# Two 64-row experts last, kept in SBUF and added in PSUM to a residual begun there

### What does this kernel compute?

```python
h2 = rms_norm(x, norm2_g) * (1 + sc2) + sh2
x  = x + g2 * grouped_moe(h2, ...)        # 16 experts, top 2 per token, d_ff 512
y  = rms_norm(x, final_g)
# grouped_moe: hid = silu(t @ w_gate) * (t @ w_up);  y = (hid * gate) @ w_down, summed over a token's two experts
# rms_norm(x, g) = x * rsqrt(mean(x * x) + EPS) * g
```

### What does the change do?

- `VISIT` ends in places 14, 5, 4, 10, 11, 15 instead of 14, 4, 10, 11, 15, 5: the last two experts have 64 rows.
- The results of both stay in `yo`. The one-hot matrix holds one of them in its lower 64 columns and the other in its upper 64; it is transposed in two parts, beside the second and the third expert, into `picks`.
- For the first three token tiles, identity matmuls put the residual into PSUM and add the first kept expert, in between the last expert's matmuls; the gathered rows and the last expert follow in the same banks, and ScalarE and VectorE read the final norm's input from PSUM. VectorE first adds the two gathered rows of tiles 0, 1 and 3 to each other.
- GpSimd's first two pairs of gathers wait for the last up and down weights, and for the down projection of the expert before the last.
- Both norms' scale and EPS go into ScalarE's Square and Sqrt; the last token tile of the second norm, and all of the final norm, are squared by halves of the columns. The last tile is stored in two halves.

```diff
-VISIT = [0, 1, 12, 2, 6, 7, 13, 3, 8, 9, 14, 4, 10, 11, 15, 5]
+VISIT = [0, 1, 12, 2, 6, 7, 13, 3, 8, 9, 14, 5, 4, 10, 11, 15]
+KEPT = 2
...
 # ScalarE
-            sc.activation(junk2, x[:, i, :], ACT.Square, accum_out=ss[:, 0, i:i + 1]).then_inc(S["ssq2_ready"], 1)
-            act.wait_ge(S["ms2_ready"], i + 1)
-            sc.activation(ss[:, 1, i:i + 1], ss[:, 0, i:i + 1], ACT.Sqrt).then_inc(S["sqrt2_ready"], 1)
+        def mean_root_halves(i, to, rows, half_done, parts, summed, rooted):
+            part = st[:, 2, i:i + 1]
+            half_done()
+            link(sc.activation(to[:, 0:512], rows[0], ACT.Square, scale=D ** -0.5, accum_out=part))
+            link(sc.activation(part, part, ACT.Identity, bias=K("eps")))
+            parts()
+            sc.activation(to[:, 512:D], rows[1], ACT.Square, scale=D ** -0.5,
+                          accum_out=ss[:, 0, i:i + 1]).then_inc(summed, 1)
+            act.wait_ge(summed, i + 1)
+            sc.activation(ss[:, 1, i:i + 1], ss[:, 0, i:i + 1], ACT.Sqrt, bias=part).then_inc(rooted, 1)
...
 # VectorE, the end
+        def finished(c):
+            inverse(c)
+            dve.wait_ge(S["rms3_ready"], c + 1)
+            for hf in range(2):
+                cols = slice(512 * hf, 512 * hf + 512)
+                rows = bank[sumbank[c][hf]][:, :] if c < BEGUN else x[:, c, cols]
+                ins = v.scalar_tensor_tensor(fy[:, c, 1, cols], rows, ss[:, 2, c:c + 1], bc[:, 2, cols], ALU.mult, ALU.mult)
+                if c == TT - 1 or hf:
+                    ins.then_inc(S["out_ready"], 1)
+        def paired(c):
+            dve.wait_ge(fy_in[c], 32)
+            v.tensor_tensor(fy[:, c, 0, :], fy[:, c, 0, :], fy[:, c, 1, :], ALU.add).then_inc(S["pair_ready"], 1)
+        def added(c):
             for hf in range(2):
                 dve.wait_ge(S["sum_ready"], 2 * c + hf + 1)
                 cols = slice(512 * hf, 512 * hf + 512)
+                v.tensor_tensor(x[:, c, cols], x[:, c, cols], bank[sumbank[c][hf]][:, :], ALU.add).then_inc(S["x2_ready"], 1)
+        paired(0)
+        paired(1)
+        finished(0)
+        paired(3)
+        finished(1)
+        finished(2)
+        added(3)
+        dve.wait_ge(fy_in[4], 32)
+        for k in range(2):
+            link(v.tensor_tensor(x[:, 4, :], x[:, 4, :], fy[:, 4, k, :], ALU.add))
+        finished(3)
+        added(4)
+        finished(4)
...
 # GpSimd
         pool.wait_ge(S["moe_stored"], 1)
+        pool.wait_ge(S["y_full"], 2 * (NE - 1))
         for c in range(TT):
+            if c < 2:
+                pool.wait_ge(w_odd[1 + c], 16 * (NE // 2) + 16)
             for k in range(2):
                 g.indirect_dma_start(fy[:, c, k, :], None, t["yd"],
...
 # TensorE
+        def chosen(c, hf, b, start, stop):
+            half = slice(64 * hf, 64 * hf + 64)
+            return mm(bank[sumbank[c][hf]][:, :], picks[b][half, c * P:(c + 1) * P], yo[half, b, 0:512],
+                      start=start, stop=stop)
+        def begin_sum(c):
+            pe.wait_ge(S["y_left"], NE - 1)
+            pe.wait_ge(S["y_right"], NE - 1)
+            for hf in range(2):
+                mm(bank[sumbank[c][hf]][:, :], ident, x[:, c, 512 * hf:512 * hf + 512], start=True, stop=False)
+            for hf in range(2):
+                chosen(c, hf, 0, False, False)
...
                 gate_up_small(bank[2], w, rows)
+                if turn(i, b) == NE - 1:
+                    begin_sum(0)
                 gate_up_small(bank[3], weights(i, b, 1), rows)
...
+            if turn(i, b) == NE - 1:
+                begin_sum(1)
+                pe.wait_ge(S["hidT_evac_a"], smalls(NE - 1))
+                pe.wait_ge(S["hidT_evac_d"], smalls(NE - 1))
+                begin_sum(2)
+                wd = weights(i, b, 2)
...
         for c in range(TT):
-            if c >= FIRST:
+            if c in PAIRED:
+                pe.wait_ge(S["pair_ready"], PAIRED.index(c) + 1)
+            elif c < BEGUN:
                 pe.wait_ge(fy_in[c], 32)
+            if c == 0 or c == BEGUN:
+                pe.wait_ge(S["y_left"], NE)
+                pe.wait_ge(S["y_right"], NE)
...
+            gathered = 1 if c in PAIRED else 2 if c < BEGUN else 0
+            for q in range(gathered):
+                for hf in range(2):
+                    mm(bank[sumbank[c][hf]][:, :], ident, fy[:, c, q, 512 * hf:512 * hf + 512],
+                       start=c >= BEGUN and q == 0, stop=False)
+            if c >= BEGUN:
+                for hf in range(2):
+                    chosen(c, hf, 0, gathered == 0, False)
             for hf in range(2):
+                chosen(c, hf, 1, False, True).then_inc(S["sum_ready"], 1)
```

More of the change, by code:

```diff
@@ L75 @@
 WTILE = VISIT.index(WIDE)
-FIRST = 3
+BEGUN = 3
+PAIRED = [0, 1, 3]
 RING = 6
 CW = [("ident", P), ("tri", P), ("ones", P), ("iota", P), ("tok", TT), ("tie", 16),
-      ("edge", 32), ("invw", 2), ("mask", 3 * 256), ("thr", 8), ("fold", 16), ("caps", NE - 2)]
+      ("edge", 32), ("invw", 2), ("mask", 3 * 256), ("thr", 8), ("fold", 16), ("caps", NE - 2), ("eps", 1)]
 CO, _o = {}, 0
@@ L129, in shape_constants @@
     put("caps", np.array([c + EXTRA * (q == WIDE) for q, c in enumerate(CAP)][2:])[None, :])
+    put("eps", EPS)
     gq, qc = p // 64, p % 64 // 8
@@ L325, in build @@
     scale = re[:, 4096:5120]
-    ylast = ra[:, 3072:4096]
+    sumbank = [(0, 1), (2, 3), (6, 7), (4, 5), (0, 1)]
+    yover = [ra[:, 3072:4096], rb[:, 12288:13312]]
+    picks = [rb[:, 13568:13568 + NTOK], picked]
     pa_, pb_ = ra[:, 4096:4416], ra[:, 4416:4736]
@@ L333, in build @@
         act_ready bm_ready smax_done pv_done spread_ready mixed_ready o_free expc_done mrow_out kcache_out vcache_out
-        ssq2_ready ms2_ready sqrt2_ready hn_ready h2_ready h2_last tiles_hot rows_hot route_ready ridx_ready oi_ready
+        ssq2_ready sqrt2_ready hn_ready h2_ready h2_last tiles_hot rows_hot route_ready ridx_ready oi_ready
         xt_full xt_evac_a xt_evac_d gu_full silu_done hid_done hidT_full hidT_evac_a hidT_evac_d y_full y_left y_right bcend_in
-        sel_ready sel_full sel_evac_a sel_evac_d tab_ready scale_ready sum_ready x2_ready ssq3_ready ms3_ready sqrt3_ready rms3_ready out_ready out_done
+        sel_ready sel_full sel_evac_a sel_evac_d tab_ready scale_ready sum_ready pair_ready x2_ready ssq3_ready sqrt3_ready rms3_ready out_ready out_done
         more_in more_xt more_xt_evac more_y more_y_evac more_out
@@ L384, in ge, with over_tiles @@
             eng.wait_ge(S[s] if isinstance(s, str) else s, n)
-    def over_tiles(eng, body, over_body=None, ahead=None):
+    def over_tiles(eng, body, over_body=None, ahead=None, after=None):
         for n in range(NE):
@@ L405, in over_tiles @@
                         eng.nop()
+            if after:
+                after()
     def turn(i, b):
@@ L419, in pieces @@
     def pieces(n):
-        return 0 if n == NE - 1 else {P: 1, 96: 6, 64: 2}[held(cap(n))]
+        return 0 if n >= NE - KEPT else {P: 1, 96: 6, 64: 2}[held(cap(n))]
     def small(n):
@@ L481, in _ @@
                              cuts[11].unsqueeze(1).to_broadcast([P, MAXOV + 1, D])).then_inc(S["zeros_out"], 16)
-                sp.dma_start(t["yd"][VISIT[-1] * P:(VISIT[-1] + 1) * P, :], cuts[11]).then_inc(S["zeros_out"], 16)
+                for q in VISIT[-KEPT:]:
+                    sp.dma_start(t["yd"][q * P:q * P + 64, :], cuts[11][0:64, :]).then_inc(S["zeros_out"], 16)
                 for c in (96, 64):
@@ L526, in store @@
                 row = place(tile) * P if isinstance(tile, int) else tile * P
-                sp.dma_start(t["yd"][bass.ds(row, P), :], yo[:, b, :]).then_inc(y_out[b], 16)
+                rows = yo[:, b, :] if isinstance(tile, int) and tile < NE else yover[b]
+                sp.dma_start(t["yd"][bass.ds(row, P), :], rows).then_inc(y_out[b], 16)
                 if isinstance(tile, int) and tile == WTILE:
@@ L572, in _ @@
                 load_more(b, NE - 2 + b, b)
-            if b == 0:
-                store(b, NE - 2)
         def over_pair(i):
@@ L593, in _ @@
         sp.sem_inc(S["moe_stored"], 1)
-        for c in range(TT):
+        for c in range(TT - 1):
             sp.wait_ge(S["out_ready"], c + 1)
[L597 to L601, removed]
+            sp.dma_start(t["y_sample"][0, c * P:(c + 1) * P], fy[:, c, 1, :]).then_inc(S["out_done"], 16)
+        for hf in range(2):
+            cols = slice(512 * hf, 512 * hf + 512)
+            sp.wait_ge(S["out_ready"], TT + hf)
+            sp.dma_start(t["y_prompt"][0, :, cols], fy[:, TT - 1, 1, cols]).then_inc(S["out_done"], 16)
+        sp.wait_ge(S["out_done"], 16 * (TT + 1))
     @block.scalar
@@ L770, in aT @@
             evac(mT[:, 0:4, i * P:(i + 1) * P], b[:, :].rearrange("p (m n) -> p m n", m=4))
-        act.wait_ge(S["zeros_out"], 16 * 4)
+        act.wait_ge(S["zeros_out"], 16 * (3 + KEPT))
         for j in range(STEPS):
@@ L796, in rms2 @@
         def rms2(i):
+            if i == TT - 1:
```

(102 more changed lines are left out.)

### Where does the old version spend its time?

One profiled execution on the slowest core, in us unless ns is written; L12 is line 12 of the kernel. 1 busy time (PEld: TensorE's weight loads), 2 busy tenths in 40 slices (PEclk: granted clock), 3 DMA queues, 4 the chain that ended last, 5 costly groups with the idle time before them and its releaser, 6 DMA issues.

```text
span 690.3 us, 13770 instructions
## 1 busy us (share of the span) xinstructions
PE 648.1 (94%) x5890; PEld 436.9 (63%) x5890; DVE 260.8 (38%) x546; ACT 136.7 (20%) x313; POOL 157.3 (23%) x183
## 2 busy tenths in 40 slices
PE   3899999999999999999989999999999989998875
PEld 2657546556446776544579795967687758755832
DVE  5310099910035884232368612022112111212176
ACT  6112200111146774211131010000010001001112
POOL 6127940810024541041104301000000000000050
PEclk9999999999999999999999999999999999999997
DMA  9996860606967303094196998979999999999783
GB/s 324 387 310 115 251 244 1 244 0 271 314 229 306 123 2 124 0 347 171 45 380 241 347 370 300 389 279 371 392 395 353 398 382 377 399 385 422 298 312 147
DMA packets 50736, 185.47 MB, mean 269 GB/s; under 512 B 7504, under 2 KB 9961, under 8 KB 46320
## 3 DMA queue, kind: packets, MB, share of 16 engines
q1 hardware_dynamic: 43408, 163.18, 63.6%
q0 software_dynamic: 7152, 21.32, 9.9%
q10 hardware_dynamic: 112, 0.04, 0.0%
HBM read 162.28 MB, written 22.31 MB: 267 GB/s over the span
## 4 chain that ended last, share of the span: by engine, by line
PE 85%; DMA 9%; issue 2%; DVE 1%; ACT 1%; POOL 1%; SPq 1%; POOLq 0%; ACTq 0%; DVEq 0%
PE bank L1955 17%; PE bank L1653 12%; PE bank L1778 10%; PE bank L1973 5%; PE bank L1717 5%; PE bank L1982 4%; PE bank L1658 4%; PE bank L1963 4%; PE bank L1596 4%; DMA slots<-in_moe_w_up 4%; PE bank L1614 3%; DMA slots<-in_w_ada 3%; PE bank L1812 2%; PE bank L1672 2%; PE bank L1936 2%
## 5 line engine op out<-in xcount | busy, mean ns | idle before, releaser
L1955 PE MATMUL bank<-rc,rb 128*64 128x108 f32 (+6 forms) x1536 | 89.5, 256 | 6.6 <-issue 4.7
L1955 PEld LDWEIGHTS bank<-rc,rb 128*64 128x64 f32 (+1 forms) x1536 | 87.9, 146 | 7.0 <-issue 4.5
L1653 PE MATMUL bank<-ra,slots 128*128 128x512 f32 x192 | 83.3, 594 | 0.0
L1778 PE MATMUL bank<-slots,rc 128*128 128x512 f32 x160 | 69.9, 593 | 0.0
L1653 PEld LDWEIGHTS bank<-ra,slots 128*128 128x128 f32 x192 | 36.2, 190 | 45.2 <-issue 44.3
L956 DVE SCALAR_TENSOR_TENSOR re<-re,cwT 128x670 f32<-128x670 f32 x60 | 52.3, 944 | 0.0
L610 ACT ACTIVATE rb<-bank 128x512 f32<-128x512 f32 (+1 forms) x64 | 30.3, 524 | 109.5 <-PE bank L1653 49.7
L1778 PEld LDWEIGHTS bank<-slots,rc 128*128 128x128 f32 x160 | 29.9, 190 | 34.9 <-issue 34.9
L1528 POOL COPY gi<-ridx 128x1 uint32<-128x1 uint32 x14 | 3.5, 250 | 202.4 <-PE bank L1936 189.9
L1409 POOL TENSOR_TENSOR mod<-mod,vecT 128x8 f32<-128x8 f32 (+1 forms) x8 | 19.6, 2452 | 125.2 <-ACT mod L610 125.1
L1281 DVE TENSOR_TENSOR re<-re,bank 128x256 f32<-128x256 f32 (+7 forms) x22 | 8.0, 368 | 99.8 <-PE bank L1955 99.8
(11 more groups left out here) (317 smaller groups left out, 864.2 us busy)
## 6 DMA issues: line engine op xcount, KB each, us to landing
slots<-in_w_ada SPq DMA_DIRECT2D x10, 2048.0 KB, 13.9
slots<-in_moe_w_gate SPq DMA_DIRECT2D x8, 2048.0 KB, 12.6
rb<-in_moe_w_gate SPq DMA_DIRECT2D x8, 2048.0 KB, 14.9
slots<-in_moe_w_up SPq DMA_DIRECT2D x8, 2048.0 KB, 15.7
slots<-in_moe_w_down SPq DMA_DIRECT2D x8, 2048.0 KB, 16.2
rb<-in_moe_w_up SPq DMA_DIRECT2D x8, 2048.0 KB, 14.6
rb<-in_moe_w_down SPq DMA_DIRECT2D x8, 2048.0 KB, 13.8
scratch_yd<-rb SPq DMA_DIRECT2D x1, 7680.0 KB, 21.2
```

Of the source, the lines that this page charges most:

```text
L1653: ins = mm(b[:, :], w[:, k, m * P:(m + 1) * P], hT[:, k, 0:NLAT], start=k == 0, stop=k == KD - 1)
L1778: ins = mm(b[:, :], mT[:, k, i * P:(i + 1) * P], wo[k // 4][:, k % 4, 512 * hf:512 * hf + 512], start=k == 4, stop=k == 3)
L1955: ins = mm(bank[q + h][a * m:a * m + m, f * n:f * n + n], w[:, k, o:o + m], rows[:, k, 0:n], start=k == 0, stop=k == KD - 1)
```

### How long did it take before?

| what | before |
|---|---|
| median of three runs | 693.13 us |
| the profiled execution | 692.17 us, span 690.3 us |
| TensorE busy | 648.1 us (94%) |
| VectorE, ScalarE busy | 260.8 us, 136.7 us |
| granted TensorE clock, mean | 0.992 |
| 560 to 600 us: DMA share, rate | 1.02, 382 to 391 GB/s |
| 630 to 643 us: TensorE busy, DMA share | 9.38 of 13.00 us, 1.03 |
| 672 to 690.3 us: TensorE busy, granted clock | 11.37 of 18.30 us, 0.78 |

### What happened to the run time?

The kernel now needs 1.8% more time.

The changed kernel took 705.4 us (703.95 to 707.32) against 693.17 us before: ratio 1.0179, 95% interval 1.0145 to 1.0214, that is 12.2 us slower. Measured again, in a second series beside two variants, it took 704.26 against 691.87 us, with the same ratio (1.0141 to 1.0216).

What follows compares the result with a forecast made beforehand. TensorE was taken to bound the end: last expert from 646, down ending near 666, sums to 680, VectorE to 688.8 against 687.33; with smaller terms about 1 us more. Predicted 694.0 us, range 689.5 to 699.0.

Steps and rivals of the forecast that it cites:

- the begun sums and their price: Three sums begun on TensorE in the last expert, between its matmuls: three times 2.7 us.
- the sums were to follow the last down projection after 0.5 us: End of the last expert: down ends near 666, the drain near 666.5, then the remaining sums run up to 680.
- the last expert was to begin near 646: After back-to-back TensorE work the last expert begins near 646, its weights already there, 2.5 us later than before.
- TensorE and not the gathers or the weights would bound the end: From 578.8 on, back-to-back TensorE work; TensorE, not the gathers, sets the sums, and the last expert's weights are already there.
- a pair of half-row matmuls at 1 us: Kept experts' 64-row halves in the sums: a pair counted as about 1 us, not 1.72.
- Putting the large expert ahead of it: Order big, big, 96-row, small, small from 578.8 on: the last expert begins 2.5 us later than before.
- The sums up to the fourth tile: Remaining TensorE sums after the drain: about 2.7, 2.7, 4.5 and 3.7 us, reaching 680.
- VectorE's chain behind the fourth sum: VectorE's additions, finishes and a wait for ScalarE, in order after 680, ending at 688.8 against 687.33 before.
- The halved last store: Storing the last tile in two halves at the kernel's end saves 0.4 us.
- The second norm: Second norm loses about 0.7 us of its chain.
- The gathers were to start 2 to 3 us earlier: Gathers, held until 654.4 by a store before, start 2 to 3 us earlier but do not set the sums.
- the last store was forecast for 688.8: VectorE's last finish, behind the fourth tile's sum, ends at 688.8 against 687.33 before.

### Why was the prediction wrong?

Forecast were 694.0 us, range 689.5 to 699.0, and a kernel that most likely would move little; measured were 705.4 us.

The main cause of the measured loss: TensorE is the bound from the late large experts to the sums, and the change gave it 8.7 us of begun sums inside the last expert, where it had almost no idle time: they made that expert 20.6 instead of 12.3 us long. With these sums alone left out (the outputs of three tiles then lack them) the kernel took 695.97 us, 1.0054 of before instead of 1.0179, about 8.7 us of the 12.2 less. With the same sums moved behind the last down projection it took 1.0081 of before, so most of this was the price of their place.

Against the trace of before, the first profile of the changed kernel is 14.7 us longer: 3.4 us ahead of the last five experts, 5.0 in them up to the start of the last, 1.9 in the last expert (20.6 instead of 18.7 us; without begun sums a 64-row expert would have saved 6.4) and 4.4 behind it. In the second profile these are 1.7, 3.4, 1.9 and 4.8.

The forecast had the begun sums and their price. What failed in it are two other steps: the sums were to follow the last down projection after 0.5 us, and TensorE stood idle for 4.5 us and resumed at its lower clock; and the last expert was to begin near 646 and began at 651.7.

Point by point:

- That TensorE and not the gathers or the weights would bound the end: right up to the last down projection. No wait for weights is left on the chain from the last large expert on. Behind it VectorE's order and TensorE's own branch bounded the end for 4.5 us.
- The begun sums were forecast at three times 2.7 us, a pair of half-row matmuls at 1 us: measured three times 2.9 us, a pair 0.93 to 1.06 us. This term was sized well. The Trainium skill's page "TensorE: Matmul & The Clock Gate", section "Part 3: Packing small matmuls — row/col tiling", says that several small matmuls can run concurrently in the same array, each in tiles of its own; the trace agrees, with four pairs of 64-row matmuls in 3.70 us, 0.93 us for a pair, where one matmul over 512 columns took 0.86.
- The last expert was to begin near 646: it began at 651.7 in the first profile and at 648.4 in the second. Putting the large expert ahead of it was priced at 2.5 us; from the first of the last five experts to the last expert's start the trace has 64.5 us before and 69.5 and 67.9 us after, so 5.0 and 3.4 us. Stalls in the 96-row expert, 2.35 and 1.66 us, about cover the difference; by their timing TensorE waited for instructions in them, as they end 2.57 and 2.35 us after a 16 KB packet of its instruction queue began. The first of the five had begun 3.4 and 1.7 us late, behind such stalls and a down projection at the lower clock at 562 us (6.04 and 5.92 instead of 3.58 us). The order was not run by itself, so its price is read from the traces, not shown by an experiment.
- The step that failed outright: that the sums follow the last down projection after a drain of 0.5 us. TensorE stood idle for 4.5 us. With the branch over the overflow experts, which is skipped, left out on TensorE it stood idle 1.7 us, waiting for VectorE's pair addition, which itself stands behind the drain in VectorE's order. So 2.8 us were the branch; a down projection half as long as before no longer covers it. The trace shows what TensorE waited for: two packets of its instruction queue (q8, which alone went from 49 to 47 packets when the branch was left out) begin in the gap, and it resumes 2.56 us after the second began; without the branch there is one. The Trainium skill's page "Runtime: NRT & Kernel Launch", section "Instruction fetch mechanics", says that a taken branch whose target is not in the sequencer's window stalls until it is fetched. The trace agrees, with 2.8 us here.
- The sums up to the fourth tile were forecast at 13.5 us and took 15.9 (676.8 to 692.7): the first ran partly at the lower clock, 3.36 instead of 1.98 us. Without the branch the clock stayed at 1.00 there and this loss did not occur.
- VectorE's chain behind the fourth sum: forecast 8.8 us, measured 9.1 (692.8 to 701.9). This was sized well. The halved last store was to save 0.4 us and saved nothing (3.1 us to the end, before 3.0).
- The second norm, ahead of the experts: its chain from VectorE's first half to ScalarE's next step fell from 3.02 to 2.57 us, so 0.45 us for the 0.7 forecast, and it ended 0.37 us later all the same. The gathers were to start 2 to 3 us earlier; they started 3.3 us later, held by the last store, but were not on the chain.

The misses add up: the last store was forecast for 688.8 and came at 701.9; 5.7 us are the late start of the last expert, 0.6 its length, 4.0 the gap, 2.4 the sums and 0.3 VectorE, 13.0 of 13.1 us. In the second profile the last expert began 2.4 us late, and the gap, 4.2 us over the forecast, was the largest miss.

### What carries over to other kernels?

Work moved ahead of a wait pays only if its engine idles there: the last expert's weights had landed, so filling its matmuls with sums only lengthened it, while with the same sums behind its down projection the kernel took 1.0081 of before instead of 1.0179, because there they covered an idle stretch. When the last large block of an engine is replaced by a small one, look for what the large one was hiding: here a skipped branch that cost 2.8 us and another engine's order of instructions. And a saving that uncovers the next limit is worth less than its length: without begun sums the gathers, released by the last store, ended TensorE's wait, and leaving out the branch too gave nothing more.

### What did the runs show of the hardware?

- TensorE's skipped branch cost 2.8 us where the work queued ahead of it lasted 3.67 us (a gap of 4.51 us, 1.72 us without the branch). Before, with 7.13 us of matmuls ahead of it, the trace has no such gap.
- By the timing TensorE also waits for instructions where no branch is; nothing was run to change this. In the eight profiles its runs of gate and up matmuls from 400 us on have 40 stalls of 0.5 to 2.6 us, called issue, and each ends 2.3 to 2.7 us after a 16 KB packet of its instruction queue q8 began. In the changed kernel the packet of 627.33 goes with the stall of 627.55 to 629.90, and in the gap at the end the packet of 674.27 with the start of the sums at 676.83. Other such packets pass without a stall.
- After 4.5 us of idle time TensorE resumed at the lower of its two levels, with a mean granted clock of 0.67 over 4.35 us; after 1.7 us it stayed at the full one. Without the begun sums, after 5.28 us of waiting for VectorE, the first sum took 3.78 us instead of 1.98, with and without the branch: the idle time alone is enough.
- In four of the profiles (the changed kernel twice, and both with the begun sums behind the down projection) the clock at 555 to 565 us fell to between 0.66 and 0.94, behind two stalls for instructions of 3.4 to 4.2 us in all while the DMA share was 0.98 to 1.02; in the other four it stayed at 1.00 behind 3.3 to 4.0 us of them. In the two profiles of the changed kernel a down projection there took 6.04 and 5.92 instead of 3.58 us. The first of the last five experts began at 580.5 to 583.7 us in the four, and at 578.6 to 579.7 in the others. What decides between the two was not found.
